# Redrawing the expert classes of a mixture-of-experts layer: from 8, 24 and 24 columns in 28 groups to 6, 22 and 28 columns in 26

### What is the reference?

```python
def moe_ffn(h, w_router, bias, w1, w3, w2, s1, s3, s2):
    xf = h.reshape(256, 1024)
    idx, wts = route(xf, w_router, bias)          # sigmoid scores, 4 of 8 expert groups, top 8 experts
    acc = zeros(256, 1024)
    for e in range(64):                           # as blocks of rows that belong to one expert
        tok, w = tokens_and_weights_of(e)
        hb = silu(xf[tok] @ w1[e]) * (xf[tok] @ w3[e])     # 1024 -> 256
        acc[tok] += w * (hb @ w2[e])                       # 256 -> 1024
    return acc + (silu(xf @ s1) * (xf @ s3)) @ s2

for l in range(2):
    x = x + g1 * mixer[l](modulate(rmsnorm(x), sh1, sc1))
    x = x + g2 * moe_ffn(modulate(rmsnorm(x), sh2, sc2), ...)
return rmsnorm(x, final_g)
```

### What does the change do?

Two columns leave the 128-row class and two leave the pairs; four join the fours. The order of groups becomes two fixed pairs, QW six times, Q, P eleven times. As an owner now lies in the last group, `down` gets a list of semaphores that give back single slots.

```diff
-WIDE = 8
-NARROW = 24
+WIDE = 6
+NARROW = 28
...
-    for kind in "QWQWQWQWQWQWPPPPPPPPPPPPWW":
+    for kind in "QWQWQWQWQWQWQPPPPPPPPPPP":
...
-            def down(f, experts, hidden_at):
+            def down(f, experts, hidden_at, freed=()):
...
+                            if h == 0 and m == 1 and j < len(freed):
+                                ins.then_inc(freed[j], 1)
                 ins.then_inc(f.down_filled, 1)
...
-                    down(f, experts, g + 1)
+                    down(f, experts, g + 1, [run_down_free[l][j] for j in range(RUN) if EXPERTS[OWNER[j]][0] == g == NG - 1])
```

### What did one profiled run look like?

The page is one execution under the profiler, slowest core; times in us unless marked ns, Lnnn a source line. Parts: engine busy times, 40 slices in busy tenths (PEclk is TensorE's granted clock), DMA queues, the critical chain, the costliest instruction groups (busy, mean ns, idle before and its releaser), DMA issues.

```text
span 1273.7 us, 16278 instructions
## 1 busy us (share of the span) xinstructions
PE 1189.8 (93%) x6252; PEld 638.3 (50%) x6252; DVE 361.1 (28%) x1140; ACT 323.8 (25%) x576; POOL 10.0 (1%) x44
## 2 busy tenths in 40 slices
PE   4999899997898999999998999997987999999996
PEld 1866447453443554554455747444433554444553
DVE  0495325222211222222124426222111122222124
ACT  1114412222221222222223213222212122222223
POOL 2000000000000000000000000000000000000000
PEclk9899999998998999999999999999988999999998
DMA  9999786999999999999998685999999999999991
GB/s 366 393 417 365 299 325 250 414 417 421 422 420 421 421 421 420 421 421 420 420 397 298 264 356 210 411 406 419 422 420 422 420 422 420 420 422 421 421 416 57
DMA packets 77533, 487.82 MB, mean 383 GB/s; under 512 B 7816, under 2 KB 8968, under 8 KB 23440
## 3 DMA queue, kind: packets, MB, share of 16 engines
q1 hardware_dynamic: 76288, 485.26, 92.8%
q10 hardware_dynamic: 1168, 1.52, 0.3%
HBM read 485.70 MB, written 1.05 MB: 382 GB/s over the span
## 4 chain that ended last, share of the span: by engine, by line
PE 77%; DMA 16%; SPq 2%; DVE 2%; ACT 1%; issue 1%; DVEq 0%; ACTq 0%
PE PS L1424 27%; DMA ring<-in_moe_w 14%; PE PS L1456 12%; PE PS L1400 7%; PE PS L1366 7%; PE PS L1469 6%; PE PS L1387 4%; PE PS L1327 3%; DMA ring<-in_ada_w 2%; SPq L459 2%; PE PS L1551 2%; PE PS L1619 1%; PE PS L1499 1%; DMA ring<-in_od_w_in 1%; PE PS L1433 1%
## 5 line engine op out<-in xcount | busy, mean ns | idle before, releaser
L1424 PE MATMUL PS<-ring,xg 128*32 128x512 f32 (+2 forms) x928 | 206.1, 632 | 28.2 <-DMA ring<-in_moe_w 28.2
L1424 PE MATMUL PS<-ring,xn 128*64 128x512 f32 (+2 forms) x960 | 201.7, 610 | 14.1 <-DMA ring<-in_moe_w 14.1
L1456 PE MATMUL PS<-ring,hidT 128*64 128x512 f32 (+2 forms) x944 | 203.9, 597 | 1.4 <-DVE hidT L1113 1.4
L1424 PEld LDWEIGHTS PS<-ring,xg 128*32 128x32 f32 (+2 forms) x928 | 71.3, 141 | 159.9 <-issue 159.9
L1118 DVE SCALAR_TENSOR_TENSOR ypair<-PS,wslot,ypair 128x1024 fp32r<-128x1024 f32 x58 | 74.4, 1283 | 226.7 <-ACT ypair L763 226.7
L1424 PEld LDWEIGHTS PS<-ring,xn 128*64 128x64 f32 (+2 forms) x960 | 66.3, 134 | 135.4 <-issue 135.4
L753 ACT ACTIVATE hid<-PS 128x256 f32<-128x256 f32 x58 | 22.3, 385 | 416.3 <-PE PS L1424 405.2
L1400 PE MATMUL PS<-hot,xh 128*128 128x256 f32 x448 | 123.6, 309 | 0.4 <-ACT xg L739 0.4
L1110 DVE TENSOR_TENSOR hid<-PS,hid 128x256 f32<-128x256 f32 x58 | 24.6, 424 | 341.7 <-ACT hid L753 341.7
L1469 PE MATMUL PS<-ypair,hotT 128*128 128x512 f32 x448 | 114.9, 398 | 0.0
L1456 PEld LDWEIGHTS PS<-ring,hidT 128*64 128x64 f32 (+2 forms) x944 | 63.9, 133 | 96.1 <-issue 89.1
(11 more groups left out here) (253 smaller groups left out, 892.2 us busy)
## 6 DMA issues: line engine op xcount, KB each, us to landing
ring<-in_moe_w SPq DMA_DIRECT2D x378, 1024.0 KB, 18.2
ring<-in_ada_w SPq DMA_DIRECT2D x48, 1024.0 KB, 12.5
ring<-in_ev_w_in SPq DMA_DIRECT2D x10, 1024.0 KB, 15.8
ring<-in_ev_w_out SPq DMA_DIRECT2D x4, 1024.0 KB, 11.8
ring<-in_sh_w SPq DMA_DIRECT2D x4, 1024.0 KB, 14.4
ring<-in_od_w_in SPq DMA_DIRECT2D x4, 1024.0 KB, 12.4
ring<-in_od_w_out SPq DMA_DIRECT2D x4, 1024.0 KB, 15.1
xg<-in_moe_w SPq DMA_DIRECT2D x2, 1024.0 KB, 13.7
```

Of the source, the lines that this page charges most:

```text
L1424: ins = M(PS[o:o + rows, 6, :], tokens_in, w13[:, :, k, :], start=(k == 0), stop=(k == KD - 1))
L1456: ins = M(PS[o:o + rows, 4 + h, :], hidT[:, m, o:o + rows], (first_tiles[2].rearrange("p (k n) -> p k n", k=2) if slots[2][0] is None else ...
```

### What were the times without the change?

| what | before |
|---|---|
| median of 3 runs | 1275.16 us |
| span of the profiled execution | 1273.7 us |
| PE (TensorE matmul) busy | 1189.8 us, 93% |
| DVE / ACT busy | 361.1 us, 28% / 323.8 us, 25% |
| HBM read | 485.70 MB, 382 GB/s over the span |
| loads of expert weights into the ring | 378 of 1 MB each |
| chain that ended last | PE 77%, DMA 16% |

### What was expected?

Both expert phases were taken as bound by the weight stream at 421 GB/s; 9 to 10 us a layer of PE lag, less 1 us for clock, gave 1275.2 - 2 x 8.5 = 1258 us, range 1249 to 1268.

### Did it help?

Run time went down by 0.65%.

The changed kernel takes 1267.3 us (median of 4 runs, 1266.38 to 1268.89) against 1276.13 us for the kernel before, run beside it (median of 4, 1272.0 to 1278.58). The ratio is 0.9935 with a 95% interval of 0.9914 to 0.9956: faster by about 9 us. The forecast was 1258 us with a range of 1249 to 1268. The median lies inside the range, but at its far end; the forecast gain was 17 us, and half of it came.

What follows compares the result with a forecast made beforehand.

Steps and rivals of the forecast that it cites:

- The two groups that it saves do not come off the time as such: Expert phases: saving two groups a layer, about 15 us of PE each, moves no byte and does not itself shorten the time.
- The loop's up then starts when its tiles have landed: Layer's end: with pairs last PE waits for weights, and the loop's up starts once its eight up tiles have landed.
- Eight up tiles land four tiles (10 us) before the stream ends: Layer's end: the loop's eight up tiles are all there four tiles, 10 us, before the weight stream ends.
- 7 us of up, with 1 us a layer off for a lower clock: Loop's up at a layer's end: takes 7 us; lower clock after PE's waits takes 1 us a layer off the gain.
- 14.6 us behind: Layer's end before the change: the loop's down ends at 1259.6 us, 14.6 us after the stream's end near 1245.
- Some 4 to 5 us behind the stream: Layer's end after the change: the loop's down ends some 4 to 5 us after the weight stream ends.
- 7 + 3 + 3.64 us less 10: Lag after the change: 7 us up, about 3 to down, 3.64 down; up starts 10 us before the stream ends.
- 9 to 10 us a layer, in layer 0 too: Gain at each layer's end: 9 to 10 us, also in layer 0, since the next mixer's loads wait for the loop's down.
- The second trip: Expert loop: an expert overflows, a layer needs another trip, 12.6 MB or 30 us, 1288 us; slower by over 0.5% had 0.12.

### Why the direction was right and the gain half of what was forecast

In this part a lag is the time from the landing of a layer's last tile of weights to the end of the last down product, that of the loop behind the groups.

**The main cause.** Both expert phases follow a stream of weights that runs at 421 GB/s in most stretches, before and after, and a layer ends as late behind its last tile as PE lags. The change takes away the lag of the two single experts that stood behind the pairs: it was 6.2 and 6.8 us (layers 0 and 1) instead of 10.1 and 11.9. With the old classes and only the order redrawn, so that pairs stand last, it was 5.4 and 6.4 us, and the kernel took 1270.75 us against 1276.98; with the new classes and two singles put back behind the pairs it was 9.4 and 9.5 us, and the kernel took 1273.93 us against 1275.09. So it was the order and not the two groups fewer, and of the 44 us of PE work that went away 35 us came back as idle time. Only half of the forecast gain came because the lag of before had been counted too large and because PE's new wait slowed the matmuls behind it.

**"The two groups that it saves do not come off the time as such": right.** With the new classes, singles behind the pairs and a single ahead of them, 26 groups a layer took 1282.59 us, 5.6 us more than the 28 of before. The lags were 11.7 and 11.4 us, about those of before; the rest is a stream that ended later.

**"The loop's up then starts when its tiles have landed": right.** In the changed kernel PE waits 7.5 us for them in both layers. Before, it came to them without a wait.

**"Eight up tiles land four tiles (10 us) before the stream ends": right.** The last of the eight landed 9.9 us ahead of the last tile of the loop in both layers (662.0 and 671.9 us, 1234.2 and 1244.1 us).

**"7 us of up, with 1 us a layer off for a lower clock": too little, a term that was mis-sized.** Behind its wait the up of the loop took 9.24 and 9.86 us instead of 7.1. PE had done 2.0 us of gather and then nothing for 7.5 us; the granted clock of the 25 us around it was 0.80, and 0.50 in the first 5.5 us of the up in layer 1, which is the lower of the two levels, 1.2 GHz. Single matmuls of that up took up to 1063 ns where 592 is usual. When 32 idle matmuls filled the wait, the clock stayed at 1.00, the up took 7.1 us, and the kernel took 1261.8 us, 5.5 us less than the changed kernel. With 22 of them, which left a wait of 2.4 us, the up still took 8.6 to 8.8 us and the kernel 1265.25 us. The Trainium skill, "TensorE: Matmul & The Clock Gate", section "HAM oscillation — how this bites in real kernels", tells of this pattern: PE waits for a DMA, its clock is throttled, and the next batch of matmuls starts cold; the trace agrees, with 9.24 and 9.86 us against 7.1.

**"14.6 us behind", taken for each layer: too much, and the larger of the two mis-sized terms.** The end of the stream had been read as near 1245 us from rates by time slices, while its last tile landed only at 1247.7 us. The lag of before was 11.9 us in layer 1 and, not looked at, 10.1 us in layer 0: 22.0 us in sum where 29.2 were counted. For the lag after the change the forecast did count from a landing, so its two ends were not measured alike.

**"Some 4 to 5 us behind the stream": right at full clock alone.** The forecast's own terms, 7 + 3 + 3.64 us less 10, give 3.6. With the wait filled by idle matmuls the lag was 4.0 us in both layers, and with the slow up 6.2 and 6.8.

**"9 to 10 us a layer, in layer 0 too": half of that.** The forecast's 17 us are 29.2 of lag before, less some 10 after, less 2 for the clock. Measured, it is 22.0 less 8.0 less 5.0, which is 9.0 us. That the time still fell inside the range is owed to the range's width and to the lag after, which at full clock was 2 us less in sum than counted. Between the two profiled executions it was 8.7 us: the last tile of layer 0 landed 1.9 us later, and from the end of that layer's loop to the last landing of layer 1 it took 1.6 us less.

**A cost that the prediction did not have: the stream at the start of the pairs.** The 1.9 us of layer 0 were lost there: from 460 to 500 us the changed kernel's stream moved 400 GB/s where the kernel before moved 421. The group of four that now stands right ahead of the pairs holds slots that the next loads need. In four kernels of this order (the changed one, those with 32 and with 22 idle matmuls ahead of the loop's up, and one with 22 there and 17 ahead of these fours) its up ended at 476.3, 475.3, 473.7 and 474.9 us, the next load was issued 0.2 us later, and this stretch moved 400, 404, 421 and 416 GB/s. How late that up ends varies between traces of the same order. Its own length is a part of it (9.74 us in the changed kernel, 7.1 at full clock), and its start another: in the changed kernel PE was late already at the fifth group of four, which comes at the same place of the order before and after. The up of that group in the kernel before, the changed kernel, and the kernels with 22 and with 32 idle matmuls at the loop:

```profile
389.12 9.16 PE PS L1424 x64
```

```profile
392.11 9.39 PE PS L1424 x64
```

```profile
389.22 9.28 PE PS L1424 x64
```

```profile
389.71 9.92 PE PS L1424 x64
```

The last two kernels have the changed order, and come within 0.6 us of before, so these 3.0 us are not shown to be the change's.

**The second trip: did not happen.** 378 expert loads before and after, and the same 485.70 MB.

### What carries over to other kernels?

Where a stream of loads sets the pace, price an order of work by how far the engine is behind the stream at the last load, and not by the work that it saves: put what computes long for few bytes early, and what computes no longer than its bytes last, as far as the stream stays full (with two singles in a row early it moved 390 GB/s where it had moved 414). When an engine that was always late comes to wait instead, price the wait itself too: here 7.5 us of idle TensorE cost 2.2 to 2.8 us of slower matmuls, at two places on the path. And take a lag from each stage that is to gain, and from the same event before and after: read off a rate by slices it was 14.6 us, from the landing of the last tile 11.9, and 10.1 in the other layer.

### What did the runs show of the hardware that was not expected?

- A part of an idle stretch was enough to slow what followed: with 2.3 to 2.4 us of idleness left behind 5.3 us of matmuls, three of four ups of the loop took 8.6 to 8.8 us, and one took 7.1 us. Filling it wholly, or to within 1.2 us, gave 7.1 us in both cases.
- The first pair's up, also behind a wait, was at full clock in some kernels of one order and slow in others: 7.1 us in both layers of the changed kernel behind waits of 2.4 and 2.5 us, 8.8 us with 22 idle matmuls at the loop behind 3.2 and 3.6 us, and 8.8 and 9.5 us with 17 more at the fours behind 3.4 and 6.0 us.
- Matmuls whose result nobody reads were worth 5.5 us of 1267.3.
- The thin end of a rate view hides when a load lands: the last tile landed 4.3 us behind the summed end of the stream before (1247.7 and 1243.4 us) and 1.3 us behind it after (1244.1 and 1242.8 us), while from the eighth up tile to the last tile it was 9.7 to 10.5 us in both layers of all eight kernels.
